# Panel 1 ahead of the last early ada piece, its first half between panel 0's halves, and that piece chunk by chunk

## The diff under test

In the load queue panel 1 comes before the last early ada piece, ada 3. Panel 1 comes in two halves, and ada 3 in four chunks in the order 0, 2, 1, 3: scale of k = 6, shift of k = 6, scale of k = 7, shift of k = 7. The coefficients of k = 6 are stored once its two chunks are summed, and those of k = 7 later. TensorE makes k = 0 to 3 of panel 0, then k = 0 to 3 of panel 1, then k = 4 and 5, 6, 7 of panel 0, then k = 4 to 7 of panel 1. The six fillers between the pairs go. ScalarE makes the high parts of panel 1's first half before the inputs k = 4 and 5, those of the second half before k = 6 and 7. VectorE spreads panel 1's low parts between the sums.

```diff
+CHUNKS = (0, 2, 1, 3)
-    order = [("ada", 0), ("ada", 1), ("w", 0), ("ada", 2), ("ada", 3), ("w", 1)]
+    order = [("ada", 0), ("ada", 1), ("w", 0), ("ada", 2), ("w", 1), ("ada", 3)]
-QUARTERED = (PLACE["ada", EARLY - 1],)
+SPLIT = {PLACE["w", 1]: 2, PLACE["ada", EARLY - 1]: GROUPS}
...
-                if n in QUARTERED:
-                    for q in range(GROUPS):
-                        rows = src.shape[1] // GROUPS
+                if n in SPLIT:
+                    for q in (0, 1) if kind == "w" else CHUNKS:
+                        rows = src.shape[1] // SPLIT[n]
...
-            for q in range(EARLY):
+            for w, k0, k1 in ((0, 0, 2), (0, 2, 4), (1, 0, 2), (1, 2, 4), (0, 4, 6), (0, 6, 7), (0, 7, 8)):
                 for tile in range(2):
-                    mm = panel_product(bank(tile), 0, tile, 2 * q, 2 * q + 2, U1, per=1, first=tile == PREV)
-                    if q == EARLY - 1:
+                    mm = panel_product(bank(2 * w + tile), w, tile, k0, k1, U1, per=1, first=tile == PREV)
+                    if k1 == KC:
                         mm.then_inc(up_done, 1)
-                stay_busy(TR + 1, (0, 4, 2, 0)[q])
             for tile in range(2):
-                panel_product(bank(2 + tile), 1, tile, 0, KC, first=tile == PREV).then_inc(up_done, 1)
+                panel_product(bank(2 + tile), 1, tile, 4, KC, first=tile == PREV).then_inc(up_done, 1)
                 gated_transposes(tile)
...
             for q in range(EARLY):
-                act.wait_ge(mod_ok, 2 * (q + 1))
+                act.wait_ge(early_ok, 2 * (q + 1))
                 act.wait_ge(x_t, q + 1)
                 for k in (2 * q, 2 * q + 1):
+                    if k == KC - 1:
+                        act.wait_ge(early_ok, 2 * EARLY + 2)
...
                 if q == 1:
                     high_part(0, 0, 4)
-            high_part(1, 0, 4)
+                    high_part(1, 0, 2)
+                if q == 2:
+                    high_part(1, 2, 4)
...
+            def early_store(k0, k1):
+
+                dve.wait_ge(ada_sum, 2 * k1)
+                for x, (unit, plus) in enumerate(((SC1, 1.0), (SH1, 0.0))):
+                    b = V_BADA + unit * KC
+                    y = coef[:, 0, x, k0:k1]
+                    dve.scalar_tensor_tensor(y, y, plus, vec[:, b + k0:b + k1], ALU.add, ALU.add).then_inc(early_ok, 1)
...
             low_part(dve, 0, 1, 4)
-            ada(2)
-            ada_store(2)
-            ada(3, 0, 1)
+            ada(2, 0, 1, 2)
+            low_part(dve, 1, 0, 1)
+            ada(2, 3)
+            early_store(4, 6)
+            low_part(dve, 1, 1, 2)
             first_input(4)
             first_input(5)
-            ada(3, 1, 4)
-            ada_store(3)
+            ada(3, *CHUNKS[0:2])
+            early_store(6, 7)
+            ada(3, CHUNKS[2])
             first_input(6)
+            ada(3, CHUNKS[3])
+            early_store(7, 8)
+            low_part(dve, 1, 2, 3)
             first_input(7)
-            low_part(dve, 1, 0, 4)
+            low_part(dve, 1, 3, 4)
```

More of the change, by code:

```diff
@@ L60, in unit_half, with late_pieces @@
     return LATE[(a - EARLY) // 2], (a - EARLY) % 2
-def pieces_of(unit):
-    return EARLY + 2 * (LATE.index(unit) + 1)
+def late_pieces(unit):
+    return 2 * (LATE.index(unit) + 1)
 TAKE = {
@@ L254, in layer @@
         w2h_ok, w2l_ok = sem("w2h_ok"), sem("w2l_ok")
-        ada_sum, mod_ok, coef_ok = sem("ada_sum"), sem("mod_ok"), sem("coef_ok")
+        ada_sum, early_ok, mod_ok, coef_ok = sem("ada_sum"), sem("early_ok"), sem("mod_ok"), sem("coef_ok")
         spread_done, gate_ok = sem("spread_done"), sem("gate_ok")
@@ L339, in landed @@
         def landed(eng, n, q):
-            if n in QUARTERED:
-                eng.wait_ge(raw_in[SLOT[n]][q], 16 * USE[n])
-            else:
-                eng.wait_ge(raw_in[SLOT[n]][0], 16 * USE[n])
+            part = q * SPLIT.get(n, 1) // GROUPS
+            eng.wait_ge(raw_in[SLOT[n]][part], 16 * USE[n])
         def width(w):
@@ L510, in spread @@
                 unit = GATES[g]
-                pe.wait_ge(mod_ok, 2 * (pieces_of(unit) - 1 + half))
+                pe.wait_ge(mod_ok, 2 * (late_pieces(unit) - 1 + half))
                 for c in range(KC // 2):
@@ L953, in gated_low, with ada @@
                 dve.tensor_tensor(gt_lo[e % 2][:, :, :], src, gt_hi[e % 2][:, :, :].bitcast(f32), ALU.subtract).then_inc(gl_ok, 1)
-            def ada(a, g0=0, g1=GROUPS):
+            def ada(a, *groups):
                 n = PLACE["ada", a]
-                for g in range(g0, g1):
+                for g in groups or range(GROUPS):
                     if a < EARLY:
@@ L987, in coefs @@
                 g, beta = (vec[:, v:v + KC] for v in ((V_G1, V_B1), (V_G2, V_B2))[s - 1])
-                dve.wait_ge(mod_ok, 2 * pieces_of((SC2, SC3)[s - 1]))
+                dve.wait_ge(mod_ok, 2 * late_pieces((SC2, SC3)[s - 1]))
                 dve.scalar_tensor_tensor(a, sc, 1.0, g, ALU.add, ALU.mult).then_inc(coef_ok, 1)
@@ L1001, in keep_coefs @@
                 bias = small[:, 64:64 + KC]
-                dve.wait_ge(mod_ok, 2 * pieces_of(GT2))
+                dve.wait_ge(mod_ok, 2 * late_pieces(GT2))
                 dve.tensor_tensor(bias, mods[:, GT2 * KC:(GT2 + 1) * KC], vec[:, V_BOUT:V_BOUT + KC], ALU.mult).then_inc(keep_ok, 1)
@@ L1067, in _ @@
             dve.wait_ge(vec_in, 16)
-            ada_store(0)
+            early_store(0, 2)
             first_input(0)
@@ L1071, in _ @@
             ada(1)
-            ada_store(1)
+            early_store(2, 4)
             low_part(dve, 0, 0, 1)
@@ L1103, in more @@
                 for a, g in taken(place):
-                    ada(a, g, g + 1)
+                    ada(a, g)
             for i in BUSY:
```

## The program it belongs to

```python
mods = silu(c) @ w_ada + b_ada                 # sh1, sc1, gt1, sh2, ...
u = h * (1.0 + sc1) + sh1
f = (silu(u @ w1) * (u @ w3)) @ w2
h = layer_norm(ALPHA * h + 0.5 * (1.0 + gt1) * f, g, b)
```

## Baseline

| what | before |
|---|---|
| time, median of 3 runs (range) | 401.2 us (400.93 to 401.75) |
| the profiled execution's own time | 402.14 us |
| span of its slowest core (core 1) | 400.2 us |
| PE busy | 364.1 us, 91% |
| DVE busy | 321.9 us, 80% |
| ACT busy | 201.5 us, 50% |
| DMA, mean | 300 GB/s |
| largest share of the chain that ended last | PE, 75% |

### Its profile

How to read it: one execution, slowest core, us unless ns; L and a number is a source line. 1 busy time by engine, 2 the same in 40 slices (tenths; PEclk the granted TensorE clock), 3 DMA queues, 4 the chain that set the end, 5 groups by cost and what they waited for, 6 DMA issues and landing times.

```text
span 400.2 us, 4525 instructions; the slowest of 8 cores (395.6 to 400.2 us)
## 1 busy us (share of the span) xinstructions
PE 364.1 (91%) x1658; PEld 285.5 (71%) x1658; DVE 321.9 (80%) x507; ACT 201.5 (50%) x312; POOL 7.0 (2%) x16
## 2 busy tenths in 40 slices
PE   3336999999999999999999999999899999989993
PEld 1315478888888888888888888855577888768871
DVE  0547884795659978878899999997699999989967
ACT  2114374444346334453615538277388777677440
POOL 0000000000000000000000030000000000010000
PEclk9986999999999999999999999999999999999997
DMA  7999999889999899998989998998999999989701
GB/s 200 327 298 355 298 342 337 321 283 331 328 339 346 286 317 341 328 321 299 312 297 309 332 308 300 331 316 303 311 345 319 314 329 345 335 285 296 265 0 52
DMA packets 14119, 120.06 MB, mean 300 GB/s; under 512 B 1489, under 2 KB 2513, under 8 KB 6034
## 3 DMA queue, kind: packets, MB, share of 16 engines
q1 hardware_dynamic: 13634, 118.33, 89.2%
q0 software_dynamic: 464, 1.45, 1.4%
HBM read 119.25 MB, written 0.52 MB: 299 GB/s over the span
## 4 chain that ended last, share of the span: by engine, by line
PE 75%; DVE 10%; DMA 10%; ACT 2%; issue 1%; SPq 1%; POOL 0%; DVEq 0%; ACTq 0%
PE ps L461 14%; PE ps L463 14%; PE ps L462 14%; PE ps L500 8%; PE ps L502 7%; PE ps L501 7%; DMA raw<-up 7%; DMA w_raw<-down 3%; PE ps L636 3%; DVE low L355 3%; DVE piece L966 2%; PE ps L487 2%; DVE w_lo L944 1%; PE ps L644 1%; PE ps L659 1%
## 5 line engine op out<-in xcount | busy, mean ns | idle before, releaser
L461 PE MATMUL ps<-high,u_hi 128*128 128x512 f32 (+1 forms) x296 | 119.3, 403 | 11.9 <-DVE low L355 10.3
L355 DVE TENSOR_TENSOR low<-raw,high 128x1024 fp32r<-128x1024 f32 (+1 forms) x100 | 115.3, 1198 | 10.7 <-ACT high L739 10.4
L463 PE MATMUL ps<-high,u_lo 128*128 128x512 f32 (+1 forms) x296 | 115.5, 390 | 0.0
L462 PE MATMUL ps<-low,u_hi 128*128 128x512 f32 (+1 forms) x296 | 115.2, 389 | 0.0
L739 ACT ACTIVATE high<-raw 128x1024 fp32r<-128x1024 f32 (+1 forms) x100 | 97.6, 1035 | 4.2 <-DMA raw<-up 4.0
L966 DVE SCALAR_TENSOR_TENSOR piece<-piece,c_row 128x1024 f32<-128x1024 f32 x72 | 84.9, 1220 | 15.5 <-DMA piece<-ada 15.5
L461 PEld LDWEIGHTS ps<-high,u_hi 128*128 128x128 f32 x296 | 56.0, 189 | 26.2 <-DVE low L355 11.3
L463 PEld LDWEIGHTS ps<-high,u_lo 128*128 128x128 f32 x296 | 55.9, 189 | 12.2
L462 PEld LDWEIGHTS ps<-low,u_hi 128*128 128x128 f32 x296 | 56.2, 190 | 10.5
L500 PE MATMUL ps<-w_hi,gt_hi 128*128 128x512 f32 (+1 forms) x154 | 56.4, 366 | 2.4 <-DVE gt_lo L953 2.4
L944 DVE TENSOR_TENSOR w_lo<-w_raw,w_hi 128x1024 fp32r<-128x1024 f32 x40 | 47.1, 1220 | 11.5 <-ACT w_hi L749 11.5
(11 more groups left out here) (119 smaller groups left out, 248.3 us busy)
## 6 DMA issues: line engine op xcount, KB each, us to landing
raw<-up SPq DMA_DIRECT2D x22, 2048.0 KB, 16.0
piece<-ada SPq DMA_DIRECT2D x17, 2048.0 KB, 15.1
w_raw<-down SPq DMA_DIRECT2D x20, 1024.0 KB, 9.3
raw<-w_in SPq DMA_DIRECT2D x2, 2048.0 KB, 17.3
raw<-w_out SPq DMA_DIRECT2D x2, 2048.0 KB, 14.3
piece<-ada SPq DMA_DIRECT2D x4, 512.0 KB, 32.5
piece<-down SPq DMA_DIRECT2D x2, 1024.0 KB, 13.5
h<-x_rows SPq DMA_DIRECT2D x2, 512.0 KB, 11.9
```

The source lines that it names most:

```text
L355: eng.tensor_tensor(low[s][:, k, 0:n], raw[s][:, k, 0:n], high[w % HIGH][:, k, 0:n].bitcast(f32), ALU.subtract).then_inc(low_ok, 1)
L461: pe.matmul(out, x_h, high[hs][:, k, 0:n], start=(k == 0), stop=False)
L462: pe.matmul(out, x_h, low[ls][:, k, 0:n], start=False, stop=False)
L463: mm = pe.matmul(out, x_l, high[hs][:, k, 0:n], start=False, stop=(k == last))
```

## Forecast, written ahead of the run

Loads bound the kernel where the change acts, and TensorE sets the end after the last inputs. Down(0) comes 3.1 us earlier, less 0.3 us for later loads: 398.4 us, range 397.1 to 400.4.

## Measured

About level: a run takes 0.3% less time than it did.

The changed kernel took 401.0 us (median of 23 runs) beside 401.83 us for the kernel before on the same chip. Some executions of any of these kernels show a lower granted clock on one die and take longer; the ratios are of the others, called the compared runs. Here the ratio is 0.997, interval 0.9956 to 0.9984: about 1.2 us gained, where 2.8 had been forecast, and the time lies above the forecast range.

What follows compares the result with a forecast made beforehand.

Steps and rivals of the forecast that it cites:

- a fall of the clock: Near 40 us, where fillers go: TensorE idle some 3 us, about 1.4 us lost, hidden by a later wait.
- worst case of 403 us: Start of the kernel: last chunk lands or is summed 5 us later and the clock stays low through the remaining products.
- The last chunk: End of this group of loads: ada 3's last chunk lands at about 50.9 us, where panel 1 had landed.
- The last input, k = 7: Before panel 0's last products: after sum, store, modulation and some VectorE queueing, ready at about 54.4 us.
- The products left: Between k = 7 and down(0): 30 products, about 6.9 us, 7.2 with the transposes.
- The base: Core 1's start: down(0) at 61.6 us instead of 64.76, 3.1 us less.
- later loads that could not follow: After down(0): most of the gain should stay, but the DMA share of 1.03 is a doubt; 0.3 us taken off.

## Looking back

### Why the prediction was wrong

**Main cause: the clock fell in the wait for the last input.** The change leaves TensorE idle for 2.1 to 3.3 us before the products of k = 7. In that wait or just behind it the granted clock fell from 2.4 to 1.2 GHz on five of eight cores, and the 30 products that remained took 9.0 to 10.2 us to the first product with w2 instead of 7.4. Over the eight cores this is 1.3 us of the 2.5 us that the reordering would have won at that point at full clock; 1.2 us were left. On two further chips, two filler calls put into this wait, and nothing else, kept the clock at full on all sixteen cores of two profiles and took 1.4 us (standard error 0.4) off the changed kernel's time. That is about half of the 2.8 us forecast; the rest of the shortfall is told below.

**The step that failed.** The prediction looked for a fall of the clock where the fillers had been taken out, near 40 us, priced it at 1.4 us and let the wait for k = 7 hide it. The place was wrong: near 40 us TensorE stood idle for 1.6 us at most and no core fell. The price was of the right size: a fall cost 1.5 to 2.8 us on a core that fell. The wait that was to hide a fall was itself the one in which the clock fell, and nothing stands behind it. A clock that stays low through the remaining products was named in the forecast's worst case of 403 us, but 401.2 - 3.1 + 5 = 403.1 is reached there by a last input 5 us late alone, so the low clock had no price in it. That the place decides is seen in the kernel before without its six filler calls: there all eight cores fell, yet its first product with w2, down(0), came at 63.80 us on the mean, against 63.73 with them, as on six cores another wait came after the slow products. On the two where the fall came in the last wait, the way from the last input to down(0) took 1.2 and 2.7 us longer than the 13.5 us of most others.

The Trainium skill, TensorE: Matmul & The Clock Gate, section "HAM oscillation — how this bites in real kernels", describes this: a wait for data between two groups of matrix products throttles the array again, and the next group starts slow. The trace agrees: 14 products instead of 24 in 5 us, at a granted clock of 0.52. The same page, section "What's actually happening", says of a kernel's first products that how many of them run slow differs from run to run. Here, in mid-kernel, the same was seen: five, four and five of eight cores fell in three profiles of the same kernel, and lost 1.5 to 2.8 us each.

**The steps that held.** The last chunk was forecast to land at 50.9 us; its sum began at 50.7 on the mean. The last input, k = 7, was forecast at 54.4 us and was ready at 53.8. The products left were reckoned at 7.2 us; where the clock stayed, they took 7.4.

**The base was one core's.** The forecast had down(0) 3.1 us earlier, counted from core 1, where down(0) had begun at 64.76 us, later than on any other; the mean was 63.73. At full clock the mean gain was 63.73 - (53.80 + 7.4) = 2.5 us. On cores that began earlier there was less to win.

**After down(0).** The prediction took off 0.3 us for later loads that could not follow; between the profiles before and after it was 0.5. From down(0) to the first normalisation the mean went from 163.44 to 163.95 us, most of it on core 0: there TensorE waited 2.7 us between 62 and 230 us, a part of it behind a w2 block that landed late, as ACT's row at 95.70 us shows:

```profile
95.70 2.01 ACT L747 ACTIVATE w_hi<-w_raw 128x1024 fp32r<-128x1024 f32 x2 [7.48 <-DMA w_raw<-down]
```

Core 0 had kept its clock and begun down(0) at 61.71 us, and still ended last, at 399.8. As the general explanation, loads that give the gain back fall away. With fillers right before down(0) that made it 2.25 us later, the mean span rose by 2.28 us (standard error 0.34), so a delay there reaches the end. A gain does too: with the clock held by the two filler calls the mean span fell by 0.8 and 1.2 us on the two chips, where the falls had cost 0.9 and 1.0 us at down(0) on the mean of the cores.

**What stays open.** The 0.3% gained on the first chip did not show on the two others: there the changed kernel's ratio to the kernel before was 0.9998 and 0.9999, with intervals of 0.3 and 0.5% either way, though the mean span of the eight cores fell by 1.2 and 0.8 us. With the fillers in the wait the mean span of the eight cores was 2.0 us below before on both chips (411.78 to 409.82, 411.86 to 409.83), but the time only 1.1 to 1.4 us: the slowest core stood 2.2 to 2.6 us above the mean, against 1.5 to 1.8 before. The last chunk's landing, which now sets the start, differs more between cores (k = 7 ready over a range of 2.3 and 2.8 us, 1.85 before); that this is why the slowest core gains less was not tried.

### What to carry to other kernels

When a change moves work from behind the last input to ahead of it, look at the wait that remains and at what runs next. If the products behind it set the end, keep TensorE at work in that wait with fillers shorter than it, or the clock can fall just when it costs most; a fall ahead of another wait cost 0.4 us at most here. Read a stretch by its count of products and its granted clock, as busy time looks the same at both levels, and read all cores, as the metric is the slowest one.

### What was not expected of the hardware

The clock fell unevenly. In three profiles of the changed kernel 14 of 24 cores fell, with waits for k = 7 of 2.0 to 3.5 us, and ten did not, with waits of 1.3 to 2.9 us; the same wait can go either way. With waits of 0.8 to 1.3 us before k = 6 in the kernel before, no core fell. On two of the three chips the granted clock was 0.81 on nearly all cores for most of the time from about 280 us on, in every kernel, and the times are some 14 us longer. The Trainium skill, TensorE: Matmul & The Clock Gate, section "Why this matters for your kernels", speaks of a 13/16 clock for products on several cores at once, and 0.8125 is what the records of these runs show. On the first chip, with the same products on all eight cores, no core was at it.
